# Gated linear attention on TensorE: the two heads of a pair one after the other instead of in turn

### Which function is being tuned?

```python
def step(s, inp):                      # one chunk of 64 tokens; run forward, and flipped
    qc, kc, vc, bc = inp
    bl = bc[..., -1:, :]
    qd = qc * jnp.exp(bc)
    kd = kc * jnp.exp(-bc)
    att = jnp.where(mask, jnp.einsum('bhid,bhjd->bhij', qd, kd), 0.0)
    o = jnp.einsum('bhid,bhdv->bhiv', qd, s) + jnp.einsum('bhij,bhjv->bhiv', att, vc)
    s = s * jnp.exp(bl)[..., 0, :, None] + jnp.einsum('bhjd,bhjv->bhdv', kc * jnp.exp(bl - bc), vc)
    return s, o
...
o = (o_f + flip(o_b)).transpose(0, 2, 1, 3)
o = _rmsnorm(o, gla_g) * jax.nn.silu(zr.reshape(bn, t, GLA_HEADS, GLA_DV))
```

### Which lines change?

In `pe_inside` and in the output of the heads, the two heads of a pair no longer take turns from product to product. All score products of head 0 are issued, then all of head 1; all output products of one head (scores times `v`, then states times `qd`, both directions) are issued, then those of the next. The sum of a head's squares now stands behind the output products of the next head. The products themselves and their number are the same.

```diff
-        pe_gla_heads(e, t, m, stat)
+        for hl in range(2):
+            pe_gla_head(e, t, m, hl, stat)
...
 def pe_inside(e, t, m, d):
     k = e.k
     e.wait_ge(k.pooled, ("kd", m, d))
     e.wait_ge(k.vector, ("qd", m, d))
-    banks = [e.bank(("inside", m, d, hl), k.vector, ("min", m, d, hl)) for hl in range(2)]
-    for tb in range(4):
-        for hl in range(2):
-            hs = slice(64 * hl, 64 * hl + 64)
-            mm = e.matmul(banks[hl][:, tb * P:(tb + 1) * P], t.kd[d, m % 2][hs, tb * P:(tb + 1) * P],
+    for hl in range(2):
+        bank = e.bank(("inside", m, d, hl), k.vector, ("min", m, d, hl))
+        hs = slice(64 * hl, 64 * hl + 64)
+        for tb in range(4):
+            mm = e.matmul(bank[:, tb * P:(tb + 1) * P], t.kd[d, m % 2][hs, tb * P:(tb + 1) * P],
                           t.qd[d, m % 2][hs, tb * P:(tb + 1) * P], True, True)
-            if tb == 3:
-                mm.then_inc(k.product, ("inside", m, d, hl))
+        mm.then_inc(k.product, ("inside", m, d, hl))
...
-def pe_gla_heads(e, t, m, stat):
-
-    k = e.k
-    banks = [e.bank(("gla", 2 * m + hl), k.scalar, ("gla_sq", 2 * m + hl)) for hl in range(2)]
-    for hl in range(2):
-        hd = 2 * m + hl
-        for d in range(2):
-            e.wait_ge(k.vector, ("max", m, d, hl))
-            for tb in range(4):
-                e.matmul(banks[hl][:, tb * P:(tb + 1) * P], t.v[:, tb, hd * P:(hd + 1) * P], t.att[:, 2 * d + hl, tb, :],
-                         d == 0 and tb == 0, False, loose=True)
-    if m:
-        pe_gla_squares(e, 2 * m - 1, stat)
+def pe_gla_head(e, t, m, hl, stat):
+    k = e.k
+    hd, hs = 2 * m + hl, slice(64 * hl, 64 * hl + 64)
+    bank = e.bank(("gla", hd), k.scalar, ("gla_sq", hd))
+    first = True
+    for d in range(2):
+        e.wait_ge(k.vector, ("max", m, d, hl))
+        for tb in range(4):
+            e.matmul(bank[:, tb * P:(tb + 1) * P], t.v[:, tb, hd * P:(hd + 1) * P], t.att[:, 2 * d + hl, tb, :], first, False,
+                     loose=True)
+            first = False
     for d in range(2):
         e.wait_ge(k.vector, ("state", m, d, 6))
         for s, c in enumerate(t.order[d][1:]):
-            for hl in range(2):
-                hs = slice(64 * hl, 64 * hl + 64)
-                mm = e.matmul(banks[hl][:, c * 64:(c + 1) * 64], t.st[d][hs, s, :], t.qd[d, m % 2][hs, c * 64:(c + 1) * 64],
-                              False, d == 1 and s == 6, loose=True)
-                if d == 1 and s == 6:
-                    mm.then_inc(k.product, ("gla", 2 * m + hl))
-    pe_gla_squares(e, 2 * m, stat)
+            mm = e.matmul(bank[:, c * 64:(c + 1) * 64], t.st[d][hs, s, :], t.qd[d, m % 2][hs, c * 64:(c + 1) * 64], False,
+                          d == 1 and s == 6, loose=True)
+    mm.then_inc(k.product, ("gla", hd))
+    if hd:
+        pe_gla_squares(e, hd - 1, stat)
```

### What did one profiled run look like?

The page is one execution under the profiler, slowest core; times in us unless marked ns, Lnnn a source line. Parts: engine busy times, 40 slices in busy tenths (PEclk is TensorE's granted clock), DMA queues, the critical chain, the costliest instruction groups (busy, mean ns, idle before and its releaser), DMA issues.

```text
span 2890.3 us, 42099 instructions
## 1 busy us (share of the span) xinstructions
PE 2788.7 (96%) x18536; PEld 2454.3 (85%) x18536; DVE 1290.8 (45%) x1635; ACT 1022.7 (35%) x1289; POOL 193.0 (7%) x182
## 2 busy tenths in 40 slices
PE   6999999978999999999999989999999999989998
PEld 5787878757877878877788789999999999978998
DVE  3333333375432334323336555555555554564554
ACT  3222223332321223322224344443634444443443
POOL 1000010010000001000001000011010010133100
PEclk9999999988999999999999999999999999999999
DMA  6444344410443434344434224555435555653452
GB/s 236 143 141 159 129 142 140 161 45 31 138 145 126 159 110 153 131 134 142 136 113 139 71 73 150 185 193 164 146 130 178 176 175 174 201 138 102 133 197 79
DMA packets 398181, 406.22 MB, mean 141 GB/s; under 512 B 7216, under 2 KB 397056, under 8 KB 397872
## 3 DMA queue, kind: packets, MB, share of 16 engines
q1 hardware_dynamic: 398000, 403.54, 42.4%
HBM read 402.38 MB, written 1.12 MB: 140 GB/s over the span
## 4 chain that ended last, share of the span: by engine, by line
PE 89%; DVE 6%; ACT 4%; issue 1%; DMA 0%; SPq 0%; POOL 0%; ACTq 0%; DVEq 0%; POOLq 0%
PE bank L96 88%; DVE w_lo L107 1%; ACT w_hi L103 1%; PE bank L99 1%; DVE tmp L115 1%; ACT x_hi L103 1%; DVE gla_att L107 1%; ACT L103 0%; DMA w_raw<-in_ada_w 0%; DVE gla_st L115 0%; DVE df_sc L124 0%; SPq L133 0%; ACT df_e L104 0%; DVE acc L121 0%; DVE gla_ls L118 0%
## 5 line engine op out<-in xcount | busy, mean ns | idle before, releaser
L107 DVE TENSOR_TENSOR w_lo<-w_raw,w_hi 128x2048 fp32r<-128x2048 f32 (+2 forms) x331 | 694.0, 2099 | 937.4 <-ACT w_hi L103 936.7
L96 PE MATMUL bank<-x_hi,w_hi 128*128 128x256 f32 (+1 forms) x3128 | 1033.5, 330 | 14.5 <-DVE w_lo L107 7.9
L96 PE MATMUL bank<-x_lo,w_hi 128*128 128x256 f32 (+1 forms) x3128 | 1023.8, 327 | 0.0
L96 PE MATMUL bank<-x_hi,w_lo 128*128 128x256 f32 (+1 forms) x3128 | 1023.3, 327 | 0.0
L103 ACT ACTIVATE w_hi<-w_raw 128x2048 fp32r<-128x2048 f32 (+2 forms) x331 | 579.1, 1753 | 587.0 <-PE bank L96 229.3
L96 PEld LDWEIGHTS bank<-x_hi,w_hi 128*128 128x128 f32 x3128 | 597.4, 191 | 80.5 <-issue 31.1
L96 PEld LDWEIGHTS bank<-x_hi,w_lo 128*128 128x128 f32 x3128 | 597.5, 191 | 50.6
L96 PEld LDWEIGHTS bank<-x_lo,w_hi 128*128 128x128 f32 x3128 | 597.5, 191 | 49.6 <-issue 0.7
L96 PE MATMUL bank<-hid_hi,w_hi 128*128 128x512 f32 (+1 forms) x1056 | 357.2, 338 | 1.3 <-ACT ada_rows L103 1.3
L96 PE MATMUL bank<-hid_hi,w_lo 128*128 128x512 f32 (+1 forms) x1056 | 355.1, 336 | 0.0
L96 PE MATMUL bank<-hid_lo,w_hi 128*128 128x512 f32 (+1 forms) x1056 | 355.1, 336 | 0.0
(11 more groups left out here) (237 smaller groups left out, 2282.6 us busy)
## 6 DMA issues: line engine op xcount, KB each, us to landing
w_raw<-in_ffn_w_in SPq DMA_DIRECT2D x88, 1024.0 KB, 5.6
w_raw<-in_ada_w SPq DMA_DIRECT2D x72, 1024.0 KB, 9.2
w_raw<-in_ffn_w_up SPq DMA_DIRECT2D x44, 1024.0 KB, 5.0
w_raw<-in_attn_w_in SPq DMA_DIRECT2D x36, 1024.0 KB, 4.9
w_raw<-in_ffn_w_out SPq DMA_DIRECT2D x32, 768.0 KB, 4.7
w_raw<-in_ret_w_in SPq DMA_DIRECT2D x24, 1024.0 KB, 5.1
w_raw<-in_ffn_w_out SPq DMA_DIRECT2D x32, 640.0 KB, 4.3
w_raw<-in_odd_w_in SPq DMA_DIRECT2D x12, 1024.0 KB, 4.9
```

The source lines that it names most:

```text
L96: return Issued(self.eng and self.eng.matmul(out, lhsT, rhs, start=start, stop=stop, skip_group_check=loose))
L107: return Issued(self.eng and self.eng.tensor_tensor(out, a, b, op))
```

### How long did it take before?

| | |
|---|---|
| time, median of 3 runs | 2892.21 us (2890.62 to 2892.72) |
| the profiled execution's own time | 2892.21 us |
| its span in the profile | 2890.3 us |
| PE (matmul) busy | 2788.7 us (96%) |
| DVE busy | 1290.8 us (45%) |
| ACT busy | 1022.7 us (35%) |
| chain that ended last | PE 89%, DVE 6%, ACT 4%, issue 1% |
| mean granted TensorE clock | 0.985 of full |

### Did it help?

The edit cost 0.65% of the run time.

| | before | changed |
|---|---|---|
| median | 2892.60 us (2890.62 to 2893.59) | 2907.17 us (2899.14 to 2917.67) |
| ratio | | 1.0065, 95% interval 1.0041 to 1.0091 |
| the profiled execution's own time | 2892.21 us | 2917.90 us |
| its span | 2890.3 us | 2915.9 us |
| its mean granted clock | 0.985 | 0.975 |

The changed kernel is slower, by 14.6 us at the median, and its time is spread: over 18 executions it runs from 2899.1 us (mean granted clock 0.982) to 2921.9 us (0.974). They fall in two groups: nine took 2899.1 to 2907.2 us at a clock of 0.979 to 0.982, nine took 2916.1 to 2921.9 us at 0.974 or 0.975, and none lies between. The profiled execution is one of the longer group, 10.7 us above the median, so its rows show the mechanism larger than the median has it. A second profiled execution, of 2907.3 us, stands at the last experiment.

What follows compares the result with a forecast made beforehand. VectorE's masks, recurrence and gate work were taken to bound the stage, TensorE mostly not. Terms of +0.2 us at the end, -0.2 at the first scores and perhaps +0.5 from clock and waits gave 2892.6 us, range 2889.6 to 2896.5.

Steps and rivals of the forecast that it cites:

- taking turns hides one head's products behind the other's: Scores and state products: halves of the partitions overlap in turn; 28 state products take 3.34 us, 0.12 each, alone 0.20.
- TensorE gains 10 to 13 us of work: Whole stage: lost overlap adds 10 to 13 us to TensorE, little of it on the path.
- its own terms: TensorE's added work: state products +2.3 us a pair, scores +0.6 to +1.3 us each of six times.
- pairs 0 and 1 can hide it: Outputs of pairs 0 and 1: the added TensorE work ends inside idle time of about 6 us.
- perhaps +0.5 from clock and waits: Allowance in the sum of the forecast: perhaps +0.5 us from clock and waits.
- in pairs 0 and 1 the longer outputs end inside the idle time: Outputs of pairs 0 and 1: their added length fits in TensorE's idle time of about 6 us.
- gave the end of the last pair +0.2 us: Last pair: products end near 668.8 against 666.6 before, the stage near 670.4 as before; +0.2 us at the end.
- head 4's other products would be about done by then: Last pair: when states of direction two come at 661.7, head 4's other products are about done.
- gating and squaring of head 4 are hidden now: End of last pair: only head 4's sum (0.95 us) and head 5's square (0.6) follow the products.
- The stated way to the slower side: Every pair: extra TensorE work delays VectorE, all 13 us land on the path, about 2905 us; slower had 0.05.

Runs made afterwards that it cites:

- the last experiment: The unaltered changed kernel run again beside the both-serial, old-order run, against the kernel before of 2890.40 us: 2911.10 us, ratio 1.0072.

### Why was the prediction wrong?

The prediction was 2892.6 us, no change; measured were 2907.2 us (ratio 1.0065, 1.0041 to 1.0091), and in a second comparison 2911.1 against 2890.4 us, +20.7.

**The main cause.** Issued one head after the other, products that contract over 64 partitions no longer overlap, and TensorE is granted less clock in this stage. Pairs 0 and 1 have waits for VectorE and ScalarE behind which the added work fits at full clock, but not always at 1.2 GHz; the end of the last pair has none. In the profiled execution (2917.9 us) TensorE was busy 97.5 us of the stage instead of 58.0, at a mean granted clock of 0.59 instead of 0.80. The lost overlap priced at full clock is 13.3 us of this 39.5 (three times 3.3 for the state products, 2 x 3.33 against 3.34, and six times 0.55 for the scores, 1.71 against 1.16); the other 26 us, by this estimate, are products at the lower clock. With the same instructions in the same order, but scores and state products contracting over all 128 partitions (another computation), the clock of the stage was 0.81, and the kernel took 2896.1 us, 4.4 us over before, though nothing overlapped there, 14 state products cost about the same at equal clock (3.24 against 3.33 us) and eight scores rather more (1.95 against 1.71). That experiment separates the clock from the lost overlap. The clock was not chance either: over the whole program it was 0.974 to 0.982 in 22 executions of the changed kernel, 0.983 to 0.986 in 33 of the kernel before, and 0.985 to 0.988 in ten with 128 partitions.

**Where the time went.** Two executions of the changed kernel were profiled. The last pair took 34.9 and 34.8 us in them instead of 24.1. Pairs 0 and 1 together lost 10.6 us in one (2917.9 us) and 0.2 in the other (2907.3 us). So the loss of the last pair is common to both, and the loss of the first two comes and goes with the clock. The 18 executions of the changed kernel in the first comparison fall in two groups, nine of 2899.1 to 2907.2 us and nine of 2916.1 to 2921.9; that pairs 0 and 1 make the difference between the groups fits these two profiles, but two are too few to show it.

**What held.** That taking turns hides one head's products behind the other's: 28 state products took 3.34 us in turn and 2 x 3.33 us one head after the other, a factor of 2.0 at full clock. The Trainium skill ("TensorE: Matmul & The Clock Gate", Part 3) says that a weight load overlaps a running matmul only when it is for another group of rows; the trace agrees by these numbers. That "TensorE gains 10 to 13 us of work" is near 13.3 us at full clock, partly by luck: its own terms at full clock give 10.5 (three times 2.3 and six times 0.6) and at half up to 14.7, and the state products gained 3.3 a pair and not 2.3. That pairs 0 and 1 can hide it at full clock: with all 128 partitions those pairs took 26.2 and 27.4 us against 26.4 and 27.7 before.

**The step that failed: the clock was taken from the rows of before.** The prediction allowed "perhaps +0.5 from clock and waits". State products and outputs were priced at full clock, as they had run before, but the change alters what TensorE does in the microseconds ahead of them. In the profiled execution of 2917.9 us the clock was 0.50 from 607 to 620 us and from 624 to 656 us. Before it fell, from 598.25 to 606 us, it was 1.00, and TensorE went with one pause of 0.58 us through transposes, products of 64 partitions one head after the other, and gate products of 32. In the other profiled execution the same products kept the full clock until about 611 us, so the products alone do not fix the moment. In the whole stage TensorE was 98% busy by the profile, more than before (74%), and was granted less. The Trainium skill ("TensorE: Matmul & The Clock Gate", table "Why this matters for your kernels") advises keeping TensorE continuously busy for matmul throughput. Busy time as the profile counts it did not bring the full clock here: 97.5 us busy of 99.6 at 0.59.

**What followed: "in pairs 0 and 1 the longer outputs end inside the idle time".** At half clock they need not. In pair 1 of the profiled execution of 2917.9 us the head-by-head outputs lasted from 642.1 to 661.0 us, VectorE waited 7.63 us for them before the second gate product, and the pair took 36.5 us instead of 27.7. The other profiled execution of the same program had more full clock in these pairs and lost nothing there (26.4 and 27.9 us).

**The end was under-priced.** The prediction gave the end of the last pair +0.2 us. From the end of the last recurrence of states to the last state product it counted 6.85 us: seven state products, a sum of squares, eight score-value products and 14 state products (these terms end at 668.6 us, not at the 668.8 written). Before, that stretch took 4.9 us (661.74 to 666.60). Measured were 15.8 us in both profiled executions (677.65 to 693.48, and 665.33 to 681.10). The premise that head 4's other products would be about done by then failed: scores and chunk updates ahead had run at half clock (3.09 and 1.97 us), the last score-value products of head 4 were still running, and all its 14 state products were still to come. Then followed 3.3 us for these 14, 1.9 for the sum, 3.8 for head 5's eight score-value products (1.7 predicted) and 6.2 for its 14 state products (2.8 predicted). At the full-clock sizes in these traces (3.33, 0.95, 2.05, 3.33) the four would take 9.7 us instead of 15.2, so by estimate about half of the 10.9 us lost in this stretch is clock. A state product is 0.24 us at full clock (3.33 / 14) and 0.445 at half, where the prediction took 0.20. What held is that gating and squaring of head 4 are hidden now: from the last state product to the start of the last sum it took 2.5 us against 3.8 before. Even with all 128 partitions the last pair took 31.6 us, as its last head too was at half clock (3.76 and 6.08 us).

**The stated way to the slower side** was that all 13 us of added work land on the path, 2905 us. The size is close to what was measured, but that is luck: part of the work stays hidden, and the clock adds more than is hidden. It had been given a chance of 0.05.

**The parts.** Each of these is over its own kernel before. With only the scores issued one head after the other the kernel took 4.0 us more; with only the state products so, in the order of before (score-value products of both heads first, then the state products), 4.9; with both, in the order of before, 9.8; with the outputs head by head and the scores in turn, 12.2; the whole change 14.6 and 20.7 in two comparisons. So the new order of the outputs adds about 11 us to the two serial parts (2911.1 against 2900.2 us on one chip), but new order and lost overlap together cost only 4.4 us with all 128 partitions: the order acts together with the clock. One difference is seen in the traces: the order of before puts 16 score-value products over 128 partitions ahead of the state products of a pair, in 3.8 to 6.5 us, and in the profiles of all four kernels with this order the clock was full when the state products began. The new order puts eight ahead of each head, and with the outputs alone head by head the clock was still half in pair 0 (14 state products in 6.23 us); in one profile of the changed kernel it was full at the same place (3.33 us). Whether that is the whole effect of the order was not isolated; it stays open.

### What carries over to other kernels?

Keep products that contract over 64 partitions alternating between the two halves: here it halved the time of the state products (3.34 us against 6.66) and took a third off that of the scores (1.16 against 1.71), and it also kept TensorE's clock up. When a change makes TensorE work longer in a stage where its clock already moves between 1.2 and 2.4 GHz, price the added work at both levels and ask whether the slack holds at the lower one; a range worked out at the clock of before is too narrow. Look first at the end of such a stage, where no other engine's work hides the products. An experiment that changes only how many partitions a product uses, at nearly the same cost per product, tells clock from overlap.

### What did the runs show of the hardware that was not expected?

- A higher busy share with a lower clock: 98% busy at 0.59 against 74% busy at 0.80, with products of 64 partitions one at a time; with 128 partitions in the same places 86% (73.1 of 85.1 us) at 0.81.
- A state product over 64 partitions costs about what one over 128 does: 14 of them 3.33 against 3.24 us at full clock, 6.23 against 6.08 at half. For eight scores it was 1.71 against 1.95 us at full clock, 3.10 against 3.21 at half.
- One program, two profiled executions: the same stage 99.6 us at a granted clock of 0.59 and 89.1 us at 0.70, with the same instructions. The changed kernel's time goes with its clock: 2899.1 us at a mean of 0.982, 2921.9 at 0.974.
